# Ten modulation steps of the second layer summed by VectorE under the first feed-forward network

**Profile.** The page is one execution under the profiler, slowest core; times in us unless marked ns, Lnnn a source line. Parts: engine busy times, 40 slices in busy tenths (PEclk is TensorE's granted clock), DMA queues, the critical chain, the costliest instruction groups (busy, mean ns, idle before and its releaser), DMA issues.

```text
span 2861.2 us, 52683 instructions
## 1 busy us (share of the span) xinstructions
PE 2728.6 (95%) x23451; PEld 2005.6 (70%) x23451; DVE 813.8 (28%) x1503; ACT 404.5 (14%) x813; POOL 773.8 (27%) x591
## 2 busy tenths in 40 slices
PE   7989999987989999999999898899999999999998
PEld 5846788864655565665555444558888878998998
DVE  3316210057120000000001268232221135542561
ACT  0032010020020000000000234310000022121100
POOL 0032008156000000000000064025555432431886
PEclk8999999998989999999999999999999989998999
DMA  9497454459829999999999320012222222212542
GB/s 307 147 328 267 140 155 148 149 204 374 291 77 382 365 374 384 384 375 381 382 380 385 91 88 16 30 59 89 89 89 82 81 74 89 89 61 87 158 160 96
DMA packets 372901, 565.26 MB, mean 198 GB/s; under 512 B 48025, under 2 KB 203329, under 8 KB 372545
## 3 DMA queue, kind: packets, MB, share of 16 engines
q1 hardware_dynamic: 349392, 554.45, 55.6%
q10 hardware_dynamic: 23280, 7.42, 1.1%
HBM read 557.62 MB, written 1.05 MB: 195 GB/s over the span
## 4 chain that ended last, share of the span: by engine, by line
PE 52%; issue 36%; DMA 4%; POOL 3%; POOLq 2%; DVE 2%; ACT 1%; ACTq 1%; DVEq 1%; SPq 0%
PE psum L947 10%; PE psum L1730 9%; PE psum L1946 5%; PE psum L1767 4%; PE psum L1809 3%; PE psum L1069 2%; PE psum L1974 2%; DMA ring<-in_ada_w 2%; PE psum L1231 2%; PE psum L1829 2%; PE psum L1556 2%; DMA sv<-in_s_log_dt 2%; PE psum L1856 1%; PE psum L985 1%; POOLq L3498 1%
## 5 line engine op out<-in xcount | busy, mean ns | idle before, releaser
L1418 PE MATMUL psum<-ring,xe 128*32 128x256 f32 x8448 | 465.7, 380 | 0.0
L1418 PEld LDWEIGHTS psum<-ring,xe 128*32 128x32 f32 x8448 | 269.7, 110 | 182.5 <-issue 8.4
L947 PE MATMUL psum<-act_in,ring 128*128 128x256 f32 x1216 | 266.5, 381 | 4.7 <-DMA ring<-in_ffn_w 2.2
L3497 POOL TENSOR_TENSOR cq<-cq,nstat 128x512 f32<-128x512 f32 x3 | 3.7, 1269 | 955.8 <-DVE nstat L3052 955.8
L947 PEld LDWEIGHTS psum<-act_in,ring 128*128 128x128 f32 x1216 | 231.6, 191 | 37.6 <-issue 2.7
L1442 PE MATMUL psum<-ring,zs 128*32 128x256 f32 x4224 | 238.5, 381 | 4.0 <-ACT zs L2250 4.0
L2978 DVE TENSOR_TENSOR zs<-zs,psum 128x128 f32<-128x128 f32 x132 | 37.9, 288 | 643.1 <-ACT zs L2246 643.0
L1442 PEld LDWEIGHTS psum<-ring,zs 128*32 128x32 f32 x4224 | 138.9, 110 | 95.0 <-issue 5.9
L3510 POOL TENSOR_TENSOR w_sums<-ring 128x512 f32<-128x512 f32 (+1 forms) x34 | 43.0, 1265 | 302.8 <-DVE ctxT L3103 132.8
L1556 PE MATMUL psum<-a,ring 128*128 128x512 f32 x224 | 99.4, 605 | 2.8 <-ACT a L2289 2.1
L3052 DVE RECIPROCAL nstat<-nstat 128x512 f32<-128x512 f32 x23 | 76.8, 3345 | 51.9 <-ACT nstat L2015 51.5
(11 more groups left out here) (537 smaller groups left out, 4314.0 us busy)
## 6 DMA issues: line engine op xcount, KB each, us to landing
ring<-in_moe_w SPq DMA_DIRECT2D x320, 512.0 KB, 7.3
ring<-in_ffn_w SPq DMA_DIRECT2D x97, 1024.0 KB, 5.2
ring<-in_ada_w SPq DMA_DIRECT2D x96, 1024.0 KB, 9.6
ring<-in_moe_w SPq DMA_DIRECT2D x88, 1024.0 KB, 8.7
ring<-in_hg_w_in SPq DMA_DIRECT2D x20, 1024.0 KB, 5.1
ring<-in_mlstm_w_in SPq DMA_DIRECT2D x16, 1024.0 KB, 8.9
ring<-in_moe_w SPq DMA_DIRECT2D x64, 256.0 KB, 5.4
ring<-in_mlstm_w_out SPq DMA_DIRECT2D x8, 1024.0 KB, 6.1
```

Source lines behind the costliest of these rows:

```text
L947: last = pe.matmul(bank(j)[:, n * T:(n + 1) * T], tile[:, k * width + n * P:k * width + (n + 1) * P], src(k), start=start and k == 0, stop ...
L1418: last = pe.matmul(psum[32 * g:32 * g + 32, r, 0:2 * P].rearrange("p (u n) -> p u n", u=2), xe[:, 2 * i + k, at:at + 32], tile[:, k, :, g ...
```

**Old kernel.**

- time, median of 3 runs (lowest, highest): 2864.74 us (2856.44, 2864.81)
- the profiled execution: time, span: 2863.0 us, 2861.2 us
- busy over the span: TensorE, VectorE, ScalarE, GpSimd: 95%, 28%, 14%, 27%
- products of the modulation steps (L985), TensorE without work until their weights landed, 150 to 300 us: 8.5 us in 8 waits
- loads of modulation tiles in the whole kernel, 1 MB each: 96, median 9.6 us to landing
- loads of feed-forward tiles of the SyncE queue, 1 MB each: 97, median 5.2 us to landing
- mean granted TensorE clock: 0.967

**Computes.**

```python
cond = jax.nn.silu(c)
for i in range(2):
    mod = cond @ ada_w[i] + ada_b[i]
    sh_m, sc_m, g_m, sh_f, sc_f, g_f = jnp.split(mod, 6, axis=-1)
    u = x * (1.0 + sc_m) + sh_m
    y = mlstm_mixer(u, ...) if i == 0 else s5_mixer(u, ...)
    x = layer_norm(DEEPNORM_ALPHA * x + (1.0 + g_m) * y, ln_mix_g[i], ln_mix_b[i])
    u = x * (1.0 + sc_f) + sh_f
    y = swiglu(u, ffn_w13, ffn_w2) if i == 0 else moe_ffn(u, ...)
    x = layer_norm(DEEPNORM_ALPHA * x + (1.0 + g_f) * y, ln_ffn_g[i], ln_ffn_b[i])
# swiglu: (silu(u @ gate) * (u @ up)) @ w2, width 2816
# then the second block (latent attention, HGRN2) on the same tokens
```

**Change tried.** The step count of batch "b" falls from 20 to 10: 8 of layer 0 and 2 of layer 1. The other ten steps of layer 1 are loaded during ffn0, two tiles of them in each of its first ten steps, between the up tile and the down tile. VectorE multiplies each of their eight 128x512 parts by a column of the conditioning vector and adds it to a running sum, so that the matrix product is left as a sum over partitions. TensorE adds the partitions in two batches (six sums after the up product of step 6, four in step 10), each followed by a product that turns the rows into columns; VectorE adds the bias. A ring slot that held a tile of a sum is free when VectorE has taken it. ffn0 is written out without loops, and semaphores of the S5 parameters are merged under new names.

```diff
@@ -55,11 +55,13 @@
 
 
 
-ADA_STEPS = {"a": 4, "b": 20, "c": 24}
+ADA_STEPS = {"a": 4, "b": 10, "c": 24}
 ADA_BATCH = {"a": 32, "b": 32, "c": 12}
 ADA_COUNT = {"a": 1, "b": 2, "c": 3}
 ADA_AT = {"a": 0, "b": 16, "c": 0}
 EARLY_Z = 2
+SUMMED, SUM_FIRST = 10, 2
+SUM_BATCHES = ((0, 6), (6, 10))
 GLU_ADA = {3: (18, 19), 4: (20,), 5: (21,), 6: (22, 23)}
 
 
@@ -114,6 +116,21 @@
     return np.concatenate(list(parts.values()), 1).astype(np.float32), where
 
 
+def ffn0_tiles():
+
+    order = []
+    for i in range(FSTEPS):
+        order += [("gate", i), ("up", i)]
+        if i < SUMMED:
+            order += [("sum", i), ("sum", i)]
+        if i:
+            order.append(("down", i - 1))
+    return order + [("down", FSTEPS - 1)]
+
+
+FFN0_TILES = ffn0_tiles()
+
+
 def reserve(counts):
 
     first, n = {}, 0
...
@@ -456,6 +487,12 @@
         zris, ztmp = (xrows[:, 0:2], xrows[:, 2:4], xrows[:, 8:10]), xrows[:, 10:12]
         xparts = (xrows[:, 4:8], xrows[:, 12:16], zs[:, 0:4], zs[:, 4:8])
         ca_tmp = ctok.rearrange("p a b c d -> p (a b c d)")[:, 0:DC * P].rearrange("p (j h) -> p j h", h=2 * SH)
+
+        def sum_at(n):
+
+            held = (bT, abT, caT)[n // 4 if n < SUM_BATCHES[0][1] else 2].rearrange("p i c s -> p (i c s)")
+            at = BANK * (n % 4 if n < SUM_BATCHES[0][1] else n - SUM_BATCHES[0][1])
+            return held[:, at:at + BANK]
 
         def turn(k, b):
 
...
@@ -800,14 +818,27 @@
                         sp.dma_start(wgates[:], w["mlstm_w_gates"][0].rearrange("(c p) g -> p c g", p=P)
                                      ).then_inc(S("mlstm_small_in"), 16)
                 ada(tile_of["ada_b"], w["ada_w"][0], 8 * 256, 16)
-                ada(tile_of["ada_b"] + 16, w["ada_w"][1], 0, 24)
+                for s in range(SUM_FIRST):
+                    for half in range(2):
+                        load_cols(tile_of["ada_b"] + 16 + 2 * s + half, w["ada_w"][1], s * BANK, BANK, k0=4 * half, kc=4)
                 t0 = tile_of["m_out"]
                 for j in range(8):
                     load_cols(t0 + j, w["mlstm_w_out"][0], 256 * (j % 4), 256, k0=8 * (j // 4))
 
             def stage_ffn0():
-                w13 = w["ffn_w13"][0]
-                ffn(tile_of["ffn0"], w13[:, 0:FF], w13[:, FF:2 * FF], w["ffn_w2"][0])
+                w13, down = w["ffn_w13"][0], w["ffn_w2"][0]
+                for n, (kind, i) in enumerate(FFN0_TILES):
+                    t = tile_of["ffn0"] + n
+                    if n >= RING and FFN0_TILES[n - RING][0] == "sum":
+                        taken = FFN0_TILES[0:n - RING + 1]
+                        sp.wait_ge(S("sum_taken"), sum(k == "sum" for k, _ in taken))
+                    if kind in ("gate", "up"):
+                        load_cols(t, w13, 256 * i + (FF if kind == "up" else 0), 256)
+                    elif kind == "down":
+                        load_rows(t, down, 256 * i)
+                    else:
+                        half = n - FFN0_TILES.index((kind, i))
+                        load_cols(t, w["ada_w"][1], (SUM_FIRST + i) * BANK, BANK, k0=4 * half, kc=4)
 
             def stage_s5():
                 sp.dma_start(order_[:], const[:, cst.shape[1]:].rearrange("p (i s) -> p i s", i=2)
@@ -816,6 +847,8 @@
                 def ada_c(s):
 
                     l, at = divmod(s, ADA_BATCH["c"])
+                    if s == 0:
+                        sp.wait_ge(S("sum_taken"), 2 * SUMMED)
                     for half in range(2):
                         load_cols(ada_tile("c", s) + half, w["ada_w_2"][l], at * BANK, BANK, k0=4 * half, kc=4)
 
...
@@ -948,7 +981,7 @@
                                          tile[:, k * width + n * P:k * width + (n + 1) * P], src(k),
                                          start=start and k == 0, stop=stop_ and k == kc - 1)
                         if n == 0 and k == 0:
-                            last.then_inc(tile_begun, 1)
+                            last.then_inc(tile_begun, begun)
                 full(last, j)
 
             def stats(j, src, n, width=T, rows=P):
...
@@ -1072,22 +1104,50 @@
                                              stop=last_step and k == 1,
                                              skip_group_check=True)
                             if n == 0 and k == 0:
-                                last.then_inc(tile_begun, 1)
+                                last.then_inc(tile_begun, tiles_begun("down", i))
                         if last_step and n % 2:
                             last.then_inc(S(f"{name}_sum"), 1)
                     if not last_step:
                         last.then_inc(S(f"{name}_down"), 1)
 
                 for i in range(steps - 1):
-                    t, j = t0 + 2 + 3 * i, step_job(name, i + 1)
-                    if before_last is not None and i == steps - 2:
+                    j = step_job(name, i + 1)
+                    if i == steps - 2:
                         before_last(0)
-                    mm_pair(t, j, lambda k: act_in[:, k])
-                    mm_pair(t + 1, j + 1, lambda k: act_in[:, k])
-                    down(t + 2, i)
-                if before_last is not None:
-                    before_last(1)
-                down(t0 + 3 * steps - 1, steps - 1, True)
+                    mm_pair(ffn0_tile("gate", i + 1), j, lambda k: act_in[:, k], begun=tiles_begun("gate", i + 1))
+                    mm_pair(ffn0_tile("up", i + 1), j + 1, lambda k: act_in[:, k])
+                    if i + 1 == 6:
+                        sum_rows(0)
+                    elif i + 1 == 7:
+                        sum_columns(0)
+                    elif i == steps - 2:
+                        sum_rows(1)
+                    down(ffn0_tile("down", i), i)
+                before_last(1)
+                sum_columns(1)
+                down(ffn0_tile("down", steps - 1), steps - 1, True)
+
+            def sum_rows(b):
+
+                j, (n0, n1) = job_of[f"sum_rows{b}"], SUM_BATCHES[b]
+                wait_free(pe, j)
+                pe.wait_ge(S("sum_taken"), 2 * n1)
+                for n in range(n0, n1):
+                    r, g = divmod(n - n0, 4)
+                    last = pe.matmul(bank(j)[32 * g:32 * g + 32], row_pick[:, 31 - r:63 - r], sum_at(n), start=r == 0,
+                                     stop=n + 4 >= n1, skip_group_check=True)
+                full(last, j)
+
+            def sum_columns(b):
+
+                j, rows = job_of[f"sum_cols{b}"], 2 - b
+                wait_free(pe, j)
+                wait_out(pe, job_of[f"sum_rows{b}"])
+                held = ident.rearrange("p (g r) -> p r g", r=32)[:, 0:rows]
+                for m in range(4):
+                    last = pe.matmul(bank(j)[:, 4 * rows * m:4 * rows * (m + 1)].rearrange("p (r g) -> p r g", g=4),
+                                     mod_rows[:, m * P:(m + 1) * P], held, start=True, stop=True)
+                full(last, j)
 
             def stage_prep():
                 pe.wait_ge(S("const_in"), 16)
@@ -1142,8 +1202,7 @@
                                                  start=False, stop=c == IC - 1 and i == 2, skip_group_check=True)
                         if c == IC - 1:
                             last.then_inc(S("gates_full"), 1)
-                    if c % 2:
-                        ada_step("b", c // 2, 1)
+                ada_step("b", 0, 1)
 
                 j = job_of["m_fsel"]
                 wait_free(pe, j)
@@ -1161,7 +1220,7 @@
                                          bd[:, 2, c0 + c], start=True, stop=True)
                     full(last, j)
                 for i in range(4):
-                    ada_step("b", 8 + i, 1)
+                    ada_step("b", 1 + i, 1)
 
                 j = job_of["m_cT"]
                 wait_free(pe, j)
@@ -1201,7 +1260,7 @@
                     full(last, j)
                     if h:
                         head_mean(h - 1)
-                    ada_step("b", 12 + 2 * h, 1)
+                    ada_step("b", 5 + h + (h > 0), 1)
 
                     wait_out(pe, j)
                     stats(j + 1, lambda s: scor[:, h % 2, s], 2)
@@ -1216,7 +1275,8 @@
                         full(last, j + 2 + g)
                     if h:
                         head_var(h - 1)
-                    ada_step("b", 13 + 2 * h, 1)
+                    if h == 0:
+                        ada_step("b", 6, 1)
                 head_mean(NH - 1)
                 ada_columns("b", 0, 1)
                 for half in range(2):
...
@@ -2151,7 +2206,15 @@
                         wait_full(act, j)
                         out_of(act.activation((bT, abT)[g // 4][:, g // 2 % 2, 4 * (g % 2):4 * (g % 2) + 4],
                                               bank(j).rearrange("p (c s) -> p c s", s=P), ACT.Copy), j)
-                silu_steps("ffn0", FSTEPS, s5_exponentials, b_out)
+                for i in range(FSTEPS):
+                    if i == 2:
+                        s5_exponentials()
+                    elif i == FSTEPS - 1:
```

(138 more changed lines are left out.)

**After the run.** Slower: a run takes 1.2% more time than it did.

The changed kernel takes 2895.23 us (median of 4 runs, 2890.93 to 2898.53) beside 2860.59 us for the kernel before in the same runs: ratio 1.012, 95% interval 1.0104 to 1.0136. That is 34.6 us slower, outside the forecast range.

The account below looks back on a forecast made before the run. The prediction took TensorE to bound both places. Losses of 32 us (down tile 1), 3.5 us (row and column products) and 2 us (clock), less 32 us from the earlier start, gave about +5 us: 2870 us, range 2848 to 2886.

Parts of the forecast that it names:

- sum 1 waits behind the S5 parameters and holds the ring: Feed-forward stage: sum 1 waits for log_dt and the parameters, delaying down tile 1's load; loses about 32 us.
- about 6 us a sum: Feed-forward stage: VectorE's eight operations near 0.68 us per sum fit under a 20 us step, hiding nine of ten sums.
- starts about 32 us earlier: Before the feed-forward stage: removed steps (13 and 5.5 us), 11 us of gaps, perhaps 3 us of slow clock.
- other way: log_dt lands 10 us sooner and the mLSTM stage saves 38 us: 2849 us; chance of faster 0.24.
- 5 us predicted: Whole kernel: net loss of about 5 us, the forecast losses less the earlier start of the feed-forward stage.

**Why the prediction was wrong.**

The prediction said 2870 us, 2848 to 2886; 2895 us was measured, beside 2861 us before.

**Main cause.** The ten sums were put on VectorE in a stage in which it is already held up, and in a weight ring whose slots VectorE now has to free. The change gains about 26 us in the mLSTM stage (with the ten sums left out the kernel took 2832.7 us, ratio 0.9906), and loses some 60 us in the feed-forward stage. In the trace the stage is 57.6 us longer. TensorE loses 20.8 us in its first seven tiles, most of it to late loads, 26 us before and in down product 1, and 16 us before and in down product 4; the kernel before lost some 10.6 us in the same stage, and the new products take some 5 us. Each of the three was reduced or removed by an edit: sum 1 put ahead of the S5 parameters gave back 25 us, GpSimd's S5 work left out (its buffers only zeroed) 23 us, the log_dt input loaded as whole rows 31 us. They overlap: sum 1 ahead and GpSimd's work left out gave 38 us together and not 48. The load of log_dt as whole rows with GpSimd's work left out gave 2841.6 us; that is less than the 2861 us of the kernel before, which however still has both.

**Right: sum 1 waits behind the S5 parameters and holds the ring.** The S5 parameters wait for the log_dt input, sum 1 stands behind them, and down tile 1 needs the slot of a tile of sum 1. The prediction put the end of the parameters 75 us into the stage, the landing of down tile 1 at 88 us, and a loss of 32 us there. In the trace the parameters end at 73 us, sum 1 at 87 us and down 1 starts at 92 us; down 2 starts at 116 us where 108 was forecast, so the loss up to there is 40 us. Most of the 8 us more is sum 1, which ended 6 us later than forecast. With sum 1 moved ahead, the 22.99 us gap before down 1 became 0.87 us.

**Wrong: "about 6 us a sum".** This is the step that failed: the prediction priced a sum at eight operations near 0.68 us, well under a step of 20 us, and so had nine of ten sums hidden. The price was taken from a VectorE operation that ran while GpSimd was idle and that reads one operand from PSUM. The running sum reads both tensors from SBUF. Alone it takes 0.75 us, near the estimate of 0.68. Beside GpSimd's S5 work, from 402 to 491 us, it took 1.7 us on average in sums 1 to 3. In sum 4 it took 3.3 us on average: 3.9 to 4.85 us as long as GpSimd's operations of 3.6 to 4.8 us ran, and 0.75 us after them. Sum 4 so took 28 us, longer than the 20.7 us of a step, and TensorE stood for 13.01 us and then ran 3.2 us longer in the next down product. With GpSimd's work left out every such operation took 0.75 us and that gap was gone. The term missing from the sum is about 22 us: 6 in sum 1, 16 at down 4. The clearest comparison has log_dt loaded as whole rows on both sides: with GpSimd's work left out as well, the time fell from 2863.0 to 2841.6 us, the wait before down 1 from 10.90 to 4.35 us, and the one of 12.63 us before down 4 was gone. GpSimd's 80 us of work under this stage stood in the profile of before. TensorE had no wait beside most of it there; VectorE had only its hidden product in each step, 0.69 us with one input in PSUM.

The Trainium skill, page "SBUF — State Buffer", section "SBUF: two separate sides", says that VectorE with two SBUF inputs and a GpSimd operation that reads SBUF exclude each other for the length of a whole instruction. The trace agrees: during sum 4 the passes are as long as the GpSimd operations beside them, while the hidden product, one of whose inputs is in PSUM, took 0.68 us at 415.48 us and 0.69 us at 444.73 and 465.45 us, in the middle of GpSimd's work.

**Too large: "starts about 32 us earlier".** The trace shows 23.5 us (input ready at 328.06 instead of 351.57 us), and the run without the sums 26 us. The prediction took every gap between the weights' loads for removed, 11 us, and 3 us of the slow clock. But one modulation step just before the values and four right after them still stand close together, and the ring holds only three steps: TensorE was without work for their tiles for 4.2 us in the changed kernel where it was 8.5 before (in the chain the 8.83 us piece at 185.06 us), and the granted clock is still 0.56 from 195 to 210 us. Ten steps gone (18.5 us) and 4.3 us of waits make 22.8, close to the 23.5 measured. That is about 9 us of the error.

**Sum of the errors.** 5 us predicted, plus 22 for sharing, plus 9 for the smaller gain, is 36 us; 34.6 were measured. The prediction's other way, 2849 us, doesn't follow from its own two parts: 10 us for an earlier log_dt and 6 us for the larger saving, taken off 2870, leave 2854. Neither part came.

**The transfer behind it.** log_dt is two loads of 8 KB, fetched in 4-byte pieces, and lands 36.9 us after its issue in the changed kernel (35.4 before). It delays more than its reader: the 1 MB load issued at 357.19 us beside it landed 33.36 us later, against a median of 5.3 us for such loads. As whole rows it landed in 6.1 us, and those late loads went with it. The prediction had the transfer delay the parameters, and through them sum 1 and down tile 1. It had no term for the loads beside it: tiles of sums 0 and 1 now hold four of the six slots, so down 0, gate 2 and up 2 are loaded while log_dt is under way, and TensorE lost 17.7 us there. Little of that shows in the total, because TensorE would then have stood for down tile 1 instead: with sum 1 ahead, the late loads stayed and 25 us were gained. The Trainium skill, page "DMA: Bandwidth & Descriptors", section "Queues, rings and completion order", says that each DMA engine alternates between the queues that have work, a packet at a time. That agrees with large loads of one queue being slowed by small pieces of another, which is all that these runs show of it. What whole rows would give the kernel before wasn't tried.

**What to carry to other kernels.**

Work that is moved under another stage's products has to be priced beside what runs there. List what each idle-looking engine waits for in that stage, and what its neighbour GpSimd does in it; here the same operation took 0.75, 1.7 or 3.3 us. And when an engine with its own waits becomes the one that frees ring slots, its waits become waits of the loads, so put such work ahead of any long wait in its program, or load the waited-for input sooner.

**What the runs showed of the hardware.**

- A VectorE operation with two SBUF inputs (scalar_tensor_tensor, 128x512, f32) took 0.75 us alone and up to 4.85 us beside GpSimd operations of 128x2048 that read SBUF. GpSimd lost little: its S5 work took 89.6 us beside the sums and 82.5 us before.
- One with a single SBUF tensor input (tensor_scalar, 128x512, f32) was slowed as well: 3.92 us beside them, 0.48 us alone. It could be slowed by GpSimd's memsets too, which have no input: it took 1.20 and 2.82 us beside them in the kernel with whole rows and no GpSimd work, though 0.50 us in the one with sum 1 ahead. The scalar_tensor_tensor operations beside the same memsets kept their 0.75 us.
- Two loads of 8 KB in 4-byte pieces took 37 us to land, and a 1 MB load beside them up to 33 us. In rows of 128 bytes they took 6.1 us.
- After TensorE had stood for 11 to 33 us, the next 32 matmuls took 9.5 to 10.2 us instead of 6.9; after 4.35 us they took 8.83, after 0.87 us 7.14. The granted clock was 0.57 in the empty stretch from 400 to 420 us.
